# Two attention mixers recut: 64-query tiles against 12 x 32 keys, and P turned by DMA

**Profiler page.** How to read it: one execution, slowest core, us unless ns; L and a number is a source line. 1 busy time by engine, 2 the same in 40 slices (tenths; PEclk the granted TensorE clock), 3 DMA queues, 4 the chain that set the end, 5 groups by cost and what they waited for, 6 DMA issues and landing times.

```text
span 3636.5 us, 64646 instructions; the slowest of 8 cores (3630.1 to 3636.5 us)
## 1 busy us (share of the span) xinstructions
PE 3334.2 (92%) x24224; PEld 1892.6 (52%) x24224; DVE 1646.5 (45%) x2819; ACT 1465.6 (40%) x2800; POOL 536.5 (15%) x727
## 2 busy tenths in 40 slices
PE   0999999999999987999998999998888988799996
PEld 0454554566666644555544554545777764344442
DVE  1223226566666765222236222236677776422126
ACT  1110126666666665100146110136477787410126
POOL 1100004211111124000015000015011112400000
PEclk9999999999999999999999999999999999899998
DMA  8421420211121122313211413211110101220402
GB/s 190 73 50 15 79 50 1 42 25 25 30 36 25 19 36 39 57 31 61 50 33 20 74 33 58 53 33 21 33 25 8 19 8 24 49 36 12 70 9 93
DMA packets 49087, 149.49 MB, mean 41 GB/s; under 512 B 4752, under 2 KB 6032, under 8 KB 47632
## 3 DMA queue, kind: packets, MB, share of 16 engines
q0 software_dynamic: 41712, 127.39, 21.0%
q1 hardware_dynamic: 7072, 17.97, 1.4%
HBM read 264.31 MB, written 8.39 MB: 75 GB/s over the span
## 4 chain that ended last, share of the span: by engine, by line
PE 79%; DVE 8%; issue 5%; ACT 5%; another core or an unknown queue 2%; DMA 1%; POOL 0%; DVEq 0%; ACTq 0%; POOLq 0%
PE psum L943 36%; PE psum L992 17%; PE psum L1050 4%; PE psum L1135 4%; PE psum L1029 3%; PE psum L1095 3%; PE psum L1071 2%; PE psum L999 2%; PE psum L1036 2%; ACT work L652 2%; DVE hT L847 1%; DVE arena L860 1%; PE psum L1075 1%; PE psum L1013 1%
## 5 line engine op out<-in xcount | busy, mean ns | idle before, releaser
L943 PE MATMUL psum<-uT,ring 128*128 128x512 bf16 (+1 forms) x6688 | 1354.3, 365 | 38.4 <-POOL uT L625 32.3
L943 PEld LDWEIGHTS psum<-uT,ring 128*128 128x128 bf16 x6688 | 653.6, 98 | 727.1 <-issue 56.6
L672 ACT ACTIVATE arena<-psum 128x512 f32<-128x512 f32 (+1 forms) x418 | 235.4, 563 | 1414.7 <-PE psum L943 1414.6
L807 DVE TENSOR_TENSOR arena<-psum,arena 128x512 bf16<-128x512 f32 (+1 forms) x418 | 271.2, 649 | 1080.3 <-ACT arena L672 1080.3
L992 PE MATMUL psum<-arena,ring 128*128 128x512 bf16 (+1 forms) x3344 | 689.1, 362 | 0.0
L652 ACT ACTIVATE work<-psum,nm 128x768 bf16<-128x768 f32 (+2 forms) x544 | 447.5, 823 | 304.4 <-DVE nm L876 300.1
L876 DVE TENSOR_REDUCE nm<-psum 128x1 f32<-128x768 f32 (+2 forms) x544 | 464.3, 854 | 233.8 <-PE psum L1075 162.5
L992 PEld LDWEIGHTS psum<-arena,ring 128*128 128x128 bf16 x3344 | 326.8, 98 | 340.5
L824 DVE SCALAR_TENSOR_TENSOR hT<-psum,Gcol,hT 128x512 f32<-128x512 f32 (+1 forms) x376 | 266.3, 709 | 428.9 <-PE psum L992 371.5
L625 POOL TENSOR_SCALAR uT<-hT,Acol,raw 128x512 bf16<-128x512 f32 (+1 forms) x202 | 284.2, 1419 | 399.4 <-ACT hT L709 389.6
L1135 PE MATMUL psum<-arena,work 128*128 128x128 bf16 (+2 forms) x2944 | 240.8, 209 | 39.9 <-DVE work L906 20.2
(11 more groups left out here) (80 smaller groups left out, 2648.1 us busy)
## 6 DMA issues: line engine op xcount, KB each, us to landing
ring<-ffn_w_in POOLq DMA_DIRECT2D x88, 512.0 KB, 9.2
ring<-w_mod POOLq DMA_DIRECT2D x72, 512.0 KB, 8.8
ring<-ffn_w_out POOLq DMA_DIRECT2D x40, 512.0 KB, 6.6
hT<-xT SPq DMA_DIRECT2D x8, 1024.0 KB, 36.4
outT<-hT SPq DMA_DIRECT2D x4, 2048.0 KB, 7.1
ring<-na_w_qk POOLq DMA_DIRECT2D x8, 512.0 KB, 6.0
ring<-wa_w_q POOLq DMA_DIRECT2D x8, 512.0 KB, 5.3
ring<-na_w_v_tb POOLq DMA_DIRECT2D x8, 496.0 KB, 5.9
```

Source lines behind the costliest of these rows:

```text
L807: e.tensor_tensor(out=gT[:, jl, off:off + n], in0=banks[2 + n_av % 2][:, 0:n], in1=sa[:, n_av % 2, 0:n], op=ALU.mult).then_inc(s_g, 1)
L943: m = e.matmul(banks[bank][:, 0:w], lhsT=of(kc), rhs=uT[:, kc, off:off + w], start=(kc == 0), stop=(kc == KC - 1))
```

**Old kernel.**

| what | value |
|---|---|
| time, median of 3 runs | 3640.05 us (3639.73 to 3641.45) |
| the profiled execution, span of its slowest core (the rows are of it) | 3636.5 us |
| spans of the 8 cores | 3630.1 to 3636.5 us |
| busy: TensorE, VectorE, ScalarE, GpSimd | 3334.2, 1646.5, 1465.6, 536.5 us |
| first and last start of a transpose of P | 672.5 and 3030.3 us |
| first feed-forward matmul | starts at 89.4 us |

**Task.**

```python
for i in range(DEPTH):                                  # DEPTH = 2
    h = ffn_sublayer(h, ...)                            # D_FF = 2816
    if i % 2 == 0:  y_lat, y_ctx = neighborhood_attention(u_lat, u_ctx, ...)
    else:           y_lat, y_ctx = window_gqa(u_lat, u_ctx, ...)
    h = layer_norm(ALPHA * h + gate * y);  h = ffn_sublayer(h, ...)
# neighborhood_attention: a query (row r, col c) sees rows clip(r-4,0,24)..+8, cols clip(c-8,0,48)..+16,
#   with a bias per head from rpb, and all 256 context keys
s_win = einsum('bcqhd,bicjhd->bhcqij', q_r, k_r) + bias;  s_ctx = einsum('bcqhd,bkhd->bhcqk', q_r, kc)
p = softmax(concatenate([s_win, s_ctx]));  o = p_win @ v_r + p_ctx @ vc
# window_gqa: q and k rotated (2-D axial), 4 key heads for 16 query heads, |pos_q - pos_k| <= 128,
#   all context keys, one sink logit per head
p = softmax(concatenate([s_win, s_ctx, s_sink]));  o = p_win @ vb + p_ctx @ vc
```

**Modification.**

- First mixer: a tile is 4 grid rows by 16 columns of queries of both heads, against 12 rows by 32 columns of keys (8 rows at the edges) and the context. Queries are gathered into the block-diagonal operand, values are moved between SBUF partitions by 16 small DMAs for each 512 tokens (`relay`) into the order of the keys.
- P is turned by one DMA transpose for each tile, issued by SyncE; the second mixer's outputs are turned by DMA as well.
- Three score buffers (six banks), scores three tiles ahead, the product three tiles behind; four buffers of P, five or four turned ones.
- Second mixer: queries and keys are projected once; a product with a permutation matrix (`swap_sb`) and two tables on GpSimd and VectorE rotate them. All keys are made ahead of the tiles. The sink logit is put into PSUM by two one-column products.
- Ring slots are given by what is free rather than in turn. x comes by token tile instead of by channel block, eight modulation weights instead of twelve stand ahead of the first feed-forward, and its first four weight chunks go tile by tile.

```diff
+PW = 656
+NP = 4
+NPT = (5, 4)
+LAG = (3, 3)
+FIRST_COL = (0, 8, 24, 32)
+FIRST = 4
+LEAD = 3
+ROPED = 512
...
-        return [(64 * r, 64 * rs_na(r), 512) for r in range(ROWS)] + [(S + 64 * i, 0, 0) for i in range(4)]
-    out = []
-    for i in range(16):
-        lo, hi = max(i - 1, 0), min(i + 1, 15)
-        out += [(128 * i, 128 * lo, 128 * (hi - lo + 1))] * 2
-    return out
-
-
-def key_blocks(k0, n):
-
-
-    blocks = [[(n, 128, 16, 0)], [(n + 128, 128, 17, 0)]]
-    ends = []
-    k = k0
-    while k < k0 + n:
-        p = k % 128
-        w_ = min(128 - p, k0 + n - k)
-        (blocks.append if w_ == 128 else ends.extend)([(k - k0, w_, k // 128, p)])
-        k += w_
-    return blocks + [ends] if ends else blocks
...
+                early = [(j, get(("win", l, w, j))) for j in rest[:FIRST]]
+                for t in tiles:
+                    for j, wi in early:
                         av(j, t, wi)
-                for j, wi in pair:
-                    av(j, 4, wi)
-                rest = rest[2:]
+                for j, wi in early:
+                    free(wi)
+                rest = rest[FIRST:]
...
+        wv = get(("vt", pr))
+        for t in range(5):
+            b = bank()
+            for half in range(2):
+                before(t)
+                steps.append(("pj", 0, "v", pr, t, half, b, wv, False))
+                yield
+            if t < 4:
+                steps.append(("relay", pr, t))
...
+        for x in range(LEAD - 1):
             turned(x)
-            if x < len(tl):
-                pr, ii = tl[x][:2]
+        for x in range(N + lag + 8):
+            scores(x + LEAD, group_at(x, 2) if l == 0 else None)
+            if lag <= x < N + lag:
+                product(x - lag)
+            done = group_at(x, 1) if l == 1 else None
+            if done:
+                steps.append(("oT",) + done)
...
+            if x + LEAD - 1 < N:
+                turned(x + LEAD - 1)
...
+    mod_halfway(0, 0)
...
+                if t < 2:
+                    w.wait_ge(s_slot[slot_of(3 + 2 * t)], landed(3 + 2 * t))
+                src = xT[:, off:off + n] if t < 4 else ctxT
+                e.dma_start(out=hT[:, :, off:off + n], in_=src.rearrange("(c p) t -> p c t", p=128)).then_inc(s_x[t], 16)
...
+                elif st[0] == "relay":
+                    _, pr, t = st
+                    w.wait_ge(s_pe, n_pe)
+                    if pr >= 2:
+                        w.wait_ge(s_pv, n_pv_at[last_of[0, pr - 2]])
+                    turned = (Vr1 if pr % 2 else Vr0)[:, 8 * t:8 * t + 8, :].rearrange("p (g b) d -> p g b d", g=2)
+                    staged = Vst[:, t % 2].rearrange("p (g b) d -> p g b d", g=2)
+                    for j in range(4):
+                        for cb in range(4):
+                            p0 = 64 * (j % 2) + FIRST_COL[cb]
+                            e.dma_start(out=turned[32 * j:32 * j + 32, :, cb, :],
+                                        in_=staged[p0:p0 + 32, :, j // 2, :]).then_inc(s_relay[t % 2], 16)
+                elif st[0] == "E":
+                    _, l, x, y, tile, holds = st
+                    nb = tile[3] // 128 + 2
+                    w.wait_ge(s_ex, n_ex_at[x])
+                    if y >= NPT[l]:
+                        w.wait_ge(s_pv, n_pv_at[x - NPT[l]])
+                    e.dma_start_transpose(out=turned_into(l, y, holds)[:, 0:nb, :],
+                                          in_=Pw[:, y % NP, 0:128 * nb]).then_inc(flipped(x)[0], 16)
+                elif st[0] == "oT":
+                    _, g, pr, q0, holds = st
+                    w.wait_ge(s_nm, g + 1)
+                    e.dma_start_transpose(out=qO[:, pr, q0:q0 + 256].rearrange("p (a b) -> p a b", a=2),
+                                          in_=normed_into(1, g, holds)).then_inc(s_oflip[g % 2], 16)
...
+                    cos = ring_view(slot_of(holds[0]), off, [4, ROPED // 4])
+                    e.tensor_tensor(out=t1, in0=qs[:, (n_rot - 1) % 2].rearrange("p (a b) -> p a b", a=4), in1=cos, op=ALU.mult).then_inc(s_t1, 1)
...
+                        w.wait_ge(s_t2, n_rot)
+                        w.wait_ge(s_t1, n_rot)
+                        e.tensor_tensor(out=dst.rearrange("p (a b) -> p a b", a=4), in0=t1, in1=t2, op=ALU.add).then_inc(s_rpp, 1)
...
+                elif st[0] == "E":
+                    _, l, x, y, tile, holds = st
+                    n = tile[3]
+                    n_ex += 1
+                    w.wait_ge(s_m, n_ex)
+                    if y >= NP:
+                        w.wait_ge(*flipped(x - NP))
+                    base = 1024 * (y % 3)
+                    e.activation(out=Pw[:, y % NP, 0:n + 256 + l], in_=psum[:, base + 512 - n:base + 768 + l], func=AF.Exp,
+                                 scale=1.0, bias=nm[:, x % 4:x % 4 + 1], accum_out=sums[:, x % 16:x % 16 + 1]).then_inc(s_ex, 1)
...
+                    sin = ring_view(slot_of(holds[1]), off, [4, ROPED // 4])
+                    e.tensor_tensor(out=t2, in0=banks[b].rearrange("p (a b) -> p a b", a=4), in1=sin, op=ALU.mult).then_inc(s_t2, 1)
...
+                    e.matmul(banks[b], lhsT=swap_sb, rhs=qs[:, (n_rot - 1) % 2], start=True, stop=True).then_inc(s_rot, 1)
+                    emptied[b] = [(s_t2, n_rot)]
...
+                        window = banks[b][:, 512 - n:512]
+                        if l == 0:
+                            if n:
+                                k0 = 256 * first_group(i)
+                                keys = kT0[:, pr % 2, k0:k0 + 2 * n].rearrange("p (r c) -> p r c", c=GW)
+                                e.matmul(window.rearrange("p (r c) -> p r c", c=32), lhsT=qv,
+                                         rhs=keys[:, :, FIRST_COL[j]:FIRST_COL[j] + 32], start=True, stop=False)
+                                for wi in tabs:
+                                    w.wait_ge(s_slot[slot_of(wi)], landed(wi))
+                                e.matmul(window, lhsT=ident, rhs=table(tabs, i, j), start=False, stop=True)
+                            m = e.matmul(banks[b + 1][:, 0:256], lhsT=qv, rhs=kT0[:, pr % 2, S:T], start=True, stop=True)
+                        else:
+                            kv = kT1[:, pr // 4, :]
+                            k0 = 128 * first_group(i)
+                            e.matmul(window, lhsT=qv, rhs=kv[:, k0:k0 + n], start=True, stop=False)
+                            e.matmul(banks[b + 1][:, 0:256], lhsT=qv, rhs=kv[:, S:T], start=True, stop=True)
+                            if i > 0:
+                                e.matmul(window[:, 0:128], lhsT=ident, rhs=mask, start=False, stop=i == 15)
+                            if i < 15:
+                                e.matmul(window[:, n - 128:n], lhsT=mask, rhs=ident, start=False, stop=True)
+                            h = 2 * pr + j
+                            w.wait_ge(s_sk, 2)
+                            e.matmul(banks[b + 1][:, 256:257], lhsT=ident, rhs=sinks[:, 0, h:h + 1], start=True, stop=False)
+                            m = e.matmul(banks[b + 1][:, 256:257], lhsT=ident, rhs=sinks[:, 1, h:h + 1], start=False, stop=True)
...
+                    for bi in range(nw + 2):
+                        if l == 0:
+                            v = values(pr, first_group(i) + bi, j) if bi < nw else values_ctx(pr)[:, bi - nw, :]
+                        else:
+                            kv = 64 * (2 * (pr // 4) + j)
+                            v = Vw[:, first_group(i) + bi if bi < nw else 16 + bi - nw, kv:kv + 64]
+                        m = e.matmul(banks[6][:, wd * slot:wd * slot + wd], lhsT=turned_into(l, y, holds)[:, bi, :], rhs=v,
+                                     start=(bi == 0), stop=(bi == nw + 1))
```

More of the change, by code:

```diff
@@ L77, in schedule, with free @@
     n_group = [0]
+    holds_of = [None]
+    inside = [None] * NSLOT
+    freed = [-1] * NSLOT
+    moved = [0] * NSLOT
     def get(key):
-        loads.append(key)
-        steps.append(("get", len(loads) - 1))
-        return len(loads) - 1
+        wi = len(loads)
+        open_slots = [(freed[j], j) for j in range(NSLOT) if freed[j] is not None and freed[j] <= max(wi - LOOKAHEAD, -1)]
+        slot = min(open_slots)[1]
+        moved[slot] += key[:2] != ("hold", 0)
+        loads.append(Load(key, slot, inside[slot], moved[slot]))
+        inside[slot], freed[slot] = wi, None
+        steps.append(("get", wi))
+        return wi
+    def free(wi):
+        freed[loads[wi].slot] = len(loads)
     def mod_step(count=1):
@@ L87, in mod_step, with mod_halfway @@
                 l, i = modq.pop(0)
-                steps.append(("mod", l, i, get(("mod", l, i))))
+                wi = get(("mod", l, i))
+                steps.append(("mod", l, i, wi))
+                free(wi)
     def mod_ensure(l, ii):
         while modq and modq[0] < (l, LPS * (ii + 1)):
+            mod_step()
+    def mod_halfway(l, ii):
+        while modq and modq[0] < (l, LPS * ii + 2 * LPS // 3):
             mod_step()
@@ L153, in ffn @@
```

(147 more changed lines are left out.)

645 lines of the change are left out of this document (336 added, 309 removed).

**Outcome.** The edit cost 6.2% of the run time.

The changed kernel took 3867.5 us (median of 5 runs), the kernel before, timed beside it, 3641.5 us. The ratio is 1.062, 95% interval 1.060 to 1.064: slower by 6.2%, 227 us between the two profiled executions (3636.5 and 3863.9 us).

The account below looks back on a forecast made before the run. TensorE sets the pace before; afterwards SyncE comes close to TensorE's need in the first mixer, and ScalarE's work limits the second. Savings 100 + 85 + 25 = 210 us give 3430 us, range 3300 to 3630.

Parts of the forecast that it names:

- A column costs 0.41 ns, and TensorE needs 136 us less in the first mixer: First mixer, TensorE: a tile loses about 1,150 columns at 0.41 ns, 0.47 us, over 288 tiles 136 us.
- If a transpose issues like those, a pair needs 29 + 29 = 58 us of SyncE: First mixer, SyncE: 64 relays every 0.46 us and 36 transposes every 0.80 need 58 us a pair, 466 us in all.
- Roughly 100 us for 28 bursts: First mixer: charge for 28 relay bursts, each holding transposes back 7.4 us, and for the DMA latency: roughly 100 us.
- The first mixer takes about 600 instead of 700 us: First mixer: TensorE's need of about 525 us, SyncE's 466 and the burst charge give about 600 instead of 700 us.
- The second about 315 instead of 400: Second mixer: with ScalarE's exponentials at 256 us and evictions 275, about 315 instead of 400 us.
- TensorE's need of 190 us: Second mixer: after losing transposes (81 us) and doubled projections (about 86 us net), TensorE alone would need about 190 us.
- The start gives 25 us: Kernel start: x by tile and eight instead of twelve modulation weights first should give 25 us.
- The strongest way to the other side: Both mixers: a transpose occupies SyncE 1.6 us, mixers need about 700 and 460 us, kernel 3675 us; slower had chance 0.19.

**Why the prediction was wrong.**

**The main cause.** The change moved work from engines to a single queue, SyncE's, and that queue became the slowest part of both mixers. For each pair of heads of the first mixer it issues 64 relays of the values and 36 transposes. A relay takes it 0.60 us (0.62 on average), a transpose 1.20 (1.34 on average in the seven pairs that have relays beside them): 40 and 48 us, with the short gaps about 96 of the 103 us that a pair takes. With the 16 relays of each 512 tokens replaced by two DMAs that carry the same bytes, in a wrong order, the first mixer's tiles fell from 825 to 578 us and the kernel from 3865 to 3608 us (3624 in a second run), beside 3641 us of the kernel before. With every transpose of P issued in two pieces, same bytes, the two mixers took 559 us more for 544 issues more. The number of issues, not the bytes, is what costs.

**"A column costs 0.41 ns, and TensorE needs 136 us less in the first mixer."** This held, and more. With the issues out of the way (two relay DMAs, plain copies for transposes) TensorE was busy 430 of 520 us, where it had been busy 593 of 627 in the kernel before: 163 us less.

**"If a transpose issues like those, a pair needs 29 + 29 = 58 us of SyncE."** Here the prediction failed. It saw the right resource and filled both terms from rows of other DMAs. A transpose was put at 0.80 us from one start to the next, from loads of a megabyte, and measured 1.34 on average (median 1.20) and 0.15 behind it: 53 instead of 29 us. A relay was put at 0.46, from the small loads at the start, and measured 0.62 and 0.04: 43 instead of 29 us. The two errors make 38 us a pair, and they put SyncE at 96 us where TensorE, with the issues out of the way, was busy some 54. The Trainium skill, page "Advanced Engine Details and Errata", section "X-Bar Transpose (TRN2)", says that "TRN2 transpose DMAs are as fast as regular DMAs". In this case they were not: the issue took 1.20 us against 0.465 of a plain copy of the same data, and by the profile's share of SyncE's queue (16.9% of 3863.9 us against 9.6% of 3695.4 us) the 608 transposes kept all 16 DMA engines about 0.49 us longer each, an estimate.

**"Roughly 100 us for 28 bursts."** A burst of 16 was to hold transposes back 7.4 us and held them 10, and ScalarE stood still before the eviction of the values as well (138 us in the first mixer's window). In the changed kernel the relays' time in the queue is about what they cost: two DMAs for 16 took 392 issues out of the window, at 0.67 us by estimate 262 us, and the mixer lost 247. What a burst costs beyond the sum shows where the queue is otherwise free. With plain copies in place of the transposes a pair needs by estimate some 66 us of SyncE and took 94 with the bursts of 16; with two relay DMAs in place of each burst the same mixer went from 751 to 527 us.

**"The first mixer takes about 600 instead of 700 us."** The 700 us were a window that the query was cut to, not the tiles: those take 631 us from the first maximum to the last product. Of the window, some 70 us are not tiles, and 600 us for the tiles alone would have been a gain of 31, not 100. Measured: 825.

**"The second about 315 instead of 400."** The 400 us were a cut window too (the tiles take 456), and ScalarE's pace was never reached. SyncE issued four transposes and one of outputs for four tiles, 6.7 to 7.8 us, and set 473 us. With plain copies in place of the transposes it was 370 us, with ScalarE busy 227 of them, so another limit lies above ScalarE's work; no run isolated it. TensorE's need of 190 us was too low as well: in the kernel with two relay DMAs and plain copies it was busy 268 us at a clock of 0.82, where it had been busy 401 at 0.99; 234 would have been left by the savings that the forecast named.

**"The start gives 25 us."** It gave nothing: the first feed-forward product starts at 89.2 us, before at 89.4. Eight modulation weights stand ahead of the modulated x, but `ffn` asks for the other four before its first product, so all twelve still stand ahead of it. GpSimd loads the last of them and the first feed-forward weights only when the x tiles are there:
```profile
79.77 0.59 POOL L695 DMA_DIRECT2D ring<-w_mod  x1
80.36 3.19 POOL L695 DMA_DIRECT2D ring<-ffn_w_in  x6
```
The x tiles wait for a modulation weight and then for each other. A piece of the chain of waits in the changed kernel:
```profile
5.39 23.02 DMA ring<-w_mod
...
28.89 17.32 SPq L647
...
46.26 24.42 DMA hT<-xT
...
80.36 8.38 DMA ring<-ffn_w_in
```
The same bytes stand in line in another order. SyncE's four issues of x stretch over 29.6 us, 17.3 of them in the third alone, where eight channel blocks took 6.4. The way to the first mixer's first maximum was longer by 35 us, 705 instead of 670. With two relay DMAs in place of 16 it came at 695, so about 10 of the 35 are the relays, which stand ahead of the keys and queries; the other 25 stay open.

**The strongest way to the other side** was named, a transpose that holds SyncE too long, with 3675 us. Its 460 us for the second mixer is near the measured 473. For the first it had 700 us and was 125 us short. Its 1.6 us for a transpose was close to the 1.5 measured with the gap; its relays stayed at 0.46 us, and over the 448 relays in the window the missing 0.20 us make about 90 of the 125. The 3675 us were only 1% over the kernel before, so the chance of 0.19 for slower hung on a sum that hardly was. Nothing in the profile before showed what a transpose costs to issue, and a term without a row deserves a wider share than that.

**The lower clock** (0.77 in the first mixer, before 1.00) went with TensorE's idle time: over the kernels with the recut tiles the granted clock, a mean between the levels of 2.4 and 1.2 GHz, was 0.71, 0.77, 0.81, 0.84, 0.86, 0.87 and 0.92 as the window of the first mixer took 1075, 818, 742, 674, 636, 569 and 520 us. What it costs by itself is bounded by TensorE's busy time for the same products, 493 us at 0.77 against 430 at 0.92: by this estimate at most 63 of the 298 us between those two windows.

**What to carry to other kernels.**

A queue that only issues DMAs is an engine with a capacity: count its instructions in the period of the loop, with a measured time for each kind, before moving anything to it. Cost goes by the instruction and hardly by its bytes, so merge first (two DMAs of 128 partitions for 16 of 32) and move to another queue second, since a burst there delays that engine's own work. And where a new kind of instruction carries the sum, measure it alone before building on it.

**What the runs showed of the hardware.**

- A DMA transpose within SBUF takes SyncE 1.20 us to issue, whether it turns two or five blocks of 128 x 128 (the outputs' two blocks: 1.19); split in two it took 1.13 us for one block and 1.27 for the rest. A plain copy of the same data takes 0.465 us. Of the relays, one of 32 partitions takes 0.60 us, one of 128 partitions with the same total of bytes in an eighth as many instructions 0.61.
- A transpose issue can be held up: the longest, 10.4 us, began while loads of 512 KB from GpSimd's queue were under way. In the last pair of the first mixer, without any relay but with weight loads beside the transposes, the DMA engines were full and 35 transposes landed after 5.5 us (median) instead of 2.6. The window and the line of issues:
```profile
1445.00:1527.00 82.00, 39.67 (x386) 25.05 (x384) 34.87 (x71) 26.73 (x67) 15.53 (x64) 0.67 1.09 115
...
ring<-work SPq DMA_TRANSPOSE x35, 5.5
```
- That pair took 83 us for 36 tiles. At 1.20 us and a gap the 36 issues would be some 49 us, but they averaged 1.95 us there, 70 us in all. The full DMA engines, at 115 GB/s, are the likelier limit behind that; no run isolated it.
- GpSimd issues the small relay in 0.539 us, a little faster than SyncE (0.597). The Trainium skill, page "DMA: Bandwidth & Descriptors", section "Rules for kernel authors", says that spreading DMAs over engines only saves issue time on the sequencer; here exactly that was what lacked, and it was worth 143 us.
